# Recurrent block opened with three input branches in three pairs of PSUM banks

## Chip, cores and metric

The kernel runs on one Trainium2 chip. Eight cores each compute one of the eight sequences of the batch with the same program; they share nothing but the chip's memory. The metric is the device time of the slowest core, in microseconds (us).

## The reference

Two layers follow each other; each is a half-weighted SwiGLU feed-forward part, a mixer, and another half-weighted feed-forward part. The mixer of layer 0 is banded attention. The mixer of layer 1, which the change touches, is a recurrent block on 2048 positions and 1024 channels:

```python
xb, gate = jnp.split(h @ w_in, 2, axis=-1)
xb = causal_depthwise_conv(xb, conv_w, conv_b)          # width 4
r = jax.nn.sigmoid(block_diag_linear(xb, w_a, b_a))
i = jax.nn.sigmoid(block_diag_linear(xb, w_x, b_x))
log_a = -LRU_C * r * jax.nn.softplus(-lam)
a = jnp.exp(log_a)
u = jnp.sqrt(-jnp.expm1(2.0 * log_a)) * (i * xb)
_, hseq = lax.associative_scan(_lru_combine, (a, u), axis=1)
y = hseq * jax.nn.gelu(gate)
return y @ w_out
```

## The kernel before

Everything stays in on-chip memory; activations are kept with channels on the 128 partitions. Each engine has its own program in a fixed order written out by hand, and semaphores tie the orders together. `claim(bank, event)` on TensorE (PE) waits until the last reader of a PSUM bank is done. There are eight banks of 128x512 float32; `psA` is banks 0 and 1, `psB` 2 and 3, `psC` 4 and 5, `psD` 6 and 7.

The recurrent block is cut into 16 units: unit k holds the 128 channels of chunk c = k // 2 and the positions of half k % 2 (1024 of them, computed as two halves of 512). For a unit the engines do the following.

- PE, `xb(k)` (L656, L653): the recurrence branch, 16 bf16 matmuls of 512 columns into a pair of banks, `XB_BANK[k]`: `psD` for unit 1 and `psA` for all others. `gm(k)` (L659): the gate branch, 16 more, into `psB` or `psC`. `block_diag(k)` (L662 to L671): two pairs of float32 products, one pair per half of 512, always through banks 6 and 7.
- ScalarE (ACT), `tap(k)` (L1026, L1027): the first tap of the convolution, out of PSUM; for an odd unit three one-column instructions first, which start from the `halo` that the even unit left. `gates(k)` (L1036, L1038): four tanh of 512 columns, out of banks 6 and 7. `decay2(k)` (L1047) and `decay(k)` (L1051): exponentials of 1024. `root(k)` (L1055): the square root. `gelu(k)` (L1011): out of the gate branch's pair.
- VectorE (DVE), `conv(k)` (L1339, and L1343 to L1347 for the halo of an even unit): the other three taps. Its end, the event `v_conv` of k, frees the unit's pair of banks and lets `block_diag(k)` go. `mul1(k)` (L1353), `clamp(k)` (L1357), `scan(k)` (L1365): the recurrence over 1024 positions; the odd unit's scan starts from the even unit's last value.
- GpSimd (POOL), `mul2(k)` (L1627): the product that the scan reads, after `root(k)` and `mul1(k)`. `gated(k)` (L1634): scan times gelu.

`xc`, `thx` and `Ab` are rings of three buffers by unit, `tha` one of four, and `halo` a single buffer. `tap(3)` waits for `mul1(0)`, since both use `xc[0]`.

The opening is spread over two places. `head(4, ...)` runs within the last tile of the feed-forward part ahead of the block, while the last squares are summed into `psD` (L417), the mean square becomes a factor (ACT L848, L857), and DVE writes the last eight pieces of `h` (L1156): there PE issues both halves of `xb(0)`, then `gm(0)`, then the first half of `gm(1)`. `lru()` then goes on with the second half of `gm(1)`, `xb(1)`, and a loop over c:

```python
for c in range(NCH):
    if c + 1 < NCH: xb(u0 + 2)
    block_diag(u0)
    block_diag(u1)
    if c + 1 < NCH: xb(u1 + 2)
    if c > 0: gm(u0); gm(u1)
```

ACT's loop is `tap(u0 + 2)`, gates and decays of both units with `tap(u1 + 2)` between them, two roots, two gelus. DVE's is the two scans of the chunk before, `conv(u0 + 2)`, `mul1` and `clamp` of both units, `conv(u1 + 2)`. After the loop come the output projection (L679), the additions to x (L1375) and the norm for the next part.

Of the kernel before, what the change touches and what calls it, by code (L numbers as in the profile page):

```python
# [6 lines left out]
F32 = mybir.dt.float32  # L7
BF16 = mybir.dt.bfloat16
AF = mybir.ActivationFunctionType
# [5 lines left out]
NCH = 8  # L15
# [178 lines left out]
class Mem:  # L194
    def __init__(self, nc):
# [64 lines left out]

        self.off = 0
        self.bd = [self.take([128, 2, 128], F32) for _ in range(2)]
        self.halo = [self.take([128, 4], F32)]
        self.carry = self.take([128, 4], F32)
        wide = [self.slots[:, 8 + j, :].bitcast(F32) for j in range(2)]
        wide += [self.take([128, H], F32) for _ in range(6)]
# [131 lines left out]
def pe_program(m, s, eng):  # L398
# [257 lines left out]
    def xb(k, halves=(0, 1)):  # L656
        branch(k, 0, XB_BANK[k], ("v_conv", k), "m_xb", halves)

    def gm(k, halves=(0, 1)):  # L659
        branch(k, 128, 2 + 2 * (k % 2), ("a_gelu", k), "m_gm", halves)  # L660
# [20 lines left out]
            ins.then_inc(*s.inc("m_lo", t, c))  # L681

    def lru():
        gm(1, (1,))
        xb(1)
        for c in range(NCH):
            u0, u1 = 2 * c, 2 * c + 1
            if c + 1 < NCH:
                xb(u0 + 2)
            block_diag(u0)  # L690
            block_diag(u1)
            if c + 1 < NCH:
                xb(u1 + 2)
            if c > 0:
                gm(u0)
                gm(u1)
        banks = [0, 1, 6, 7, 2, 3, 4, 5]
        for c in range(NCH):
            lru_out(0, c, banks[c], range(0, 7))
        for c in range(NCH):  # L700
            lru_out(0, c, banks[c], range(7, 8))
        moments = []
        for t in range(1, NT):

            moments += [("none",)] * (12, 0, 4)[t - 1] + norm_moments(t - 1)
            if t < NT - 1:
                for c in range(NCH):
                    lru_out(t, c, c % 4, range(8))
                    for _ in range(2):
                        if moments:  # L710
                            moment(5, moments.pop(0))
                    moment(5, ("collect", t, c))
            else:
                for what in last_tile(moments, True):
                    if what[0] == "chunk":
                        lru_out(t, what[1], what[1] % 4, range(8))
                    else:
                        moment(5, what)


    def head(stage, piece):
        if stage in FFN_OF_STAGE:
            f = FFN_OF_STAGE[stage]
            if piece == 1:
                up(f, 0, 0)
            elif piece == 2:
                gate(f, 0, 0)
                up(f, 0, 1)
            elif piece == 3:
                gate(f, 0, 1)  # L730
                up(f, 0, 2)
                gate(f, 0, 2)
        elif stage == 1:
            if piece == 1:
                qk(0, 0, 0, 0, 0)
                qk(0, 0, 0, 0, 1)
            elif piece == 2:
                qk(0, 0, 1, 1, 0)
                qk(0, 0, 1, 1, 1)
                qk(0, 1, 0, 2, 0)  # L740
                qk_sum(0, 0, 0, 4)
                qk(0, 1, 0, 2, 1)
            elif piece == 3:
                qk(0, 1, 1, 3, 0)
                qk_sum(0, 0, 1, 5)
                qk(0, 1, 1, 3, 1)
                for which in range(2):
                    qk(0, 2, which, which, 0)
                    qk_sum(0, 1, which, 4 + which)
                    qk(0, 2, which, which, 1)  # L750
        elif stage == 4:
            if piece == 1:
                xb(0, (0,))
            elif piece == 2:
                xb(0, (1,))
                gm(0)
            elif piece == 3:
                gm(1, (0,))

    def ffn_rest(f):  # L760
        up(f, 0, 3)
# [29 lines left out]

XB_BANK = [6 if k == 1 else 0 for k in range(NU)]

LW_GROUP = (0, 1, 1, 2, 2, 3, 3, 4)
LW_LAST = (0, 2, 4, 6, 7)
# [6 lines left out]
def act_program(m, s, eng):  # L804
# [208 lines left out]
    def tap(k):  # L1013

        c = k // 2
        if k >= 3:
            act.wait_ge("v_mul1", k - 3)
        act.wait_ge("m_xb", k, 1)
        xc, src, w = m.xc[k % 3], m.pair[XB_BANK[k] // 2], m.cvcol(CV_CW + 3 * 8 + c)
        lo = 0  # L1020
        if k % 2 == 1:

            act.wait_ge("v_conv", k - 1)
            lo = 3
            for f in range(lo):
                act.go(eng.activation(out=xc[:, f:f + 1], in_=src[:, f:f + 1], func=AF.Identity, scale=w, bias=m.halo[0][:, f:f + 1]))  # L1026
        act.go(eng.activation(out=xc[:, lo:H], in_=src[:, lo:H], func=AF.Identity, scale=w, bias=m.cvcol(CV_CB + c))).then_inc(*s.inc("a_tap", k))  # L1027

    def gates(k, halves=(0, 1)):
# [26 lines left out]

    def lru():
        tap(0)
        tap(1)
        for c in range(NCH):  # L1060
            u0, u1 = 2 * c, 2 * c + 1
            if c + 1 < NCH:
                tap(u0 + 2)
            gates(u0)
            gates(u1, (0,))
            decay2(u0)
            gates(u1, (1,))
            decay2(u1)
            decay(u0)
            if c + 1 < NCH:  # L1070
                tap(u1 + 2)
            decay(u1)
            root(u0)
            root(u1)
            gelu(u0)
            gelu(u1)
        for c in range(NCH):
            moment(5, ("collect", 0, c))
        moments = []
        for t in range(1, NT):  # L1080

            moments += [("none",)] * (12, 0, 4)[t - 1] + norm_moments(t - 1)
            if t < NT - 1:
                for c in range(NCH):
                    for _ in range(2):
                        if moments:
                            moment(5, moments.pop(0))
                    moment(5, ("collect", t, c))
            else:
                for what in last_tile(moments, True):  # L1090
                    moment(5, what)
# [50 lines left out]
def dve_program(m, s, eng):  # L1142
# [184 lines left out]
    def conv(k):  # L1327
        c, mh = k // 2, k % 2
        cw = [m.cvcol(CV_CW + j * 8 + c) for j in range(4)]
        cb = m.cvcol(CV_CB + c)  # L1330
        xc, src = m.xc[k % 3], m.pair[XB_BANK[k] // 2]
        for j in (2, 1, 0):
            sh = 3 - j
            if j == 2:
                dve.wait_ge("a_tap", k)
            else:
                dve.wait_ge("v_conv", k, j + 1)
            key = (k,) if mh == 1 and j == 0 else (k, j)
            dve.go(eng.scalar_tensor_tensor(out=xc[:, sh:H], in0=src[:, 0:H - sh], scalar=cw[j], in1=xc[:, sh:H], op0=ALU.mult, op1=ALU.add)).then_inc(*s.inc("v_conv", *key))  # L1339
        if mh == 0:  # L1340

            halo = m.halo[0]
            dve.go(eng.tensor_scalar(out=halo[:, 0:3], in0=src[:, H - 3:H], scalar1=cw[0], scalar2=cb, op0=ALU.mult, op1=ALU.add)).then_inc(*s.inc("v_halo", k, 0))  # L1343
            dve.wait_ge("v_halo", k, 0)
            dve.go(eng.scalar_tensor_tensor(out=halo[:, 0:2], in0=src[:, H - 2:H], scalar=cw[1], in1=halo[:, 0:2], op0=ALU.mult, op1=ALU.add)).then_inc(*s.inc("v_halo", k, 1))
            dve.wait_ge("v_halo", k, 1)
            dve.go(eng.scalar_tensor_tensor(out=halo[:, 0:1], in0=src[:, H - 1:H], scalar=cw[2], in1=halo[:, 0:1], op0=ALU.mult, op1=ALU.add)).then_inc(*s.inc("v_conv", k))  # L1347
# [28 lines left out]

    def lru():
        conv(0)
        conv(1)
        for c in range(NCH):  # L1380
            u0, u1 = 2 * c, 2 * c + 1
            if c > 0:
                scan(u0 - 2)
                scan(u1 - 2)
            if c + 1 < NCH:
                conv(u0 + 2)
            mul1(u0)
            clamp(u0)
            mul1(u1)
            clamp(u1)  # L1390
            if c + 1 < NCH:
                conv(u1 + 2)
        scan(NU - 2)
        scan(NU - 1)
        banks = [0, 1, 6, 7, 2, 3, 4, 5]
        for c in range(NCH):
            lru_add(0, c, banks[c])
        moments = []
        for t in range(1, NT):

            moments += [("none",)] * (12, 0, 4)[t - 1] + norm_moments(t - 1)
            if t < NT - 1:
                for c in range(NCH):
                    lru_add(t, c, c % 4)
                    for _ in range(2):
                        if moments:
                            moment(5, moments.pop(0))
                    moment(5, ("collect", t, c))
            else:
                for what in last_tile(moments, True):  # L1410
                    if what[0] == "chunk":
                        lru_add(t, what[1], what[1] % 4)
                    else:
                        moment(5, what)
# [451 lines left out]
```

## Time and profile before

| what | value |
|---|---|
| time, median of 3 runs | 2545.87 us (2544.02 to 2547.89) |
| the profiled execution's own time | 2547.79 us |
| its span on the slowest core (core 6) | 2546.3 us |
| spans of the other seven cores | 2538.5 to 2543.5 us |
| PE busy on core 6 | 2458.9 us, 97% of the span |
| DVE, ACT, POOL busy | 1141.0, 806.6 and 453.3 us |
| weight loads of the branches (`wa<-lru_win`, 8 of 512 KB) | 5.3 us to landing, median |
| the recurrent block's rounds on core 6 | about 1825 to 2035 us |

The span is the time from the first to the last instruction of a core. Starts in the rows below are microseconds from the start of that core's span. A busy PE is not a PE at its peak: the page counts a matmul from its issue to its modelled end, so that neighbours overlap. PEclk is the clock granted to TensorE as a share of the full 2.4 GHz.

### The profile page before, as it was taken

The numbers are of one execution on the slowest core, as the hardware profiler recorded it, in microseconds if no ns is written. First come the engines' busy times: TensorE is split into PE (matmuls) and PEld (weight loads), VectorE is DVE, ScalarE is ACT, GpSimd is POOL, SyncE is SP. The second block draws the span as 40 slices with busy tenths as digits, with TensorE's granted clock in tenths as the row PEclk, the third lists the DMA queues.
The fourth block names the chain that finished last, engine by engine and source line by source line (L and its number), as shares of the span: only waits on it lengthen the run. The fifth ranks groups of instructions, "written<-read, shape, count | busy, mean of one in ns | idle before, by whom it ended". The sixth has DMA issues, their size and how long they took to land.

```text
span 2546.3 us, 29690 instructions; the slowest of 8 cores (2538.5 to 2546.3 us)
## 1 busy us (share of the span) xinstructions
PE 2458.9 (97%) x11758; PEld 1101.2 (43%) x11990; DVE 1141.0 (45%) x1803; ACT 806.6 (32%) x1189; POOL 453.3 (18%) x459
## 2 busy tenths in 40 slices
PE   6999999989999999999999999999989999999999
PEld 2444444444443344444444444444433344444444
DVE  3243242646667643242345234243678762433423
ACT  5101102567778420101133110102488741011010
POOL 0100002422222710000032000002334551000000
PEclk9999999999999999999999999999999999999999
DMA  6512212111011132213112312211111114122123
GB/s 162 83 26 45 42 26 42 25 21 34 18 22 26 26 52 49 42 27 57 25 17 45 64 30 38 50 25 26 25 23 32 29 26 83 26 46 40 27 46 116
DMA packets 56090, 105.80 MB, mean 42 GB/s; under 512 B 4624, under 2 KB 5776, under 8 KB 55952
## 3 DMA queue, kind: packets, MB, share of 16 engines
q0 software_dynamic: 44288, 83.90, 19.9%
q1 hardware_dynamic: 11664, 19.99, 2.6%
q8 instruction: 95, 1.56, 0.3%
q14 instruction: 43, 0.35, 0.0%
HBM read 179.37 MB, written 8.39 MB: 74 GB/s over the span
## 4 chain that ended last, share of the span: by engine, by line
PE 85%; DVE 5%; issue 4%; ACT 3%; POOL 2%; DMA 2%; SPq 0%; POOLq 0%; ACTq 0%; DVEq 0%; another core or an unknown queue 0%
PE psC L467 24%; PE psB L456 24%; PE psA L448 24%; PE psD L517 3%; PE psD L536 2%; PE psC L575 1%; DVE scr L1365 1%; PE psD L588 1%; PE psC L579 1%; POOL scr L1627 1%; DMA x<-xT 1%; DMA wa<-attn_win 1%; DVE act L1339 1%; PE psB L559 1%; PE psA L559 1%
## 5 line engine op out<-in xcount | busy, mean ns | idle before, releaser
L448 PE MATMUL psA<-h,wa 128*128 128x512 bf16 x2764 | 665.2, 380 | 7.6 <-DVE h L1156 4.5
L456 PE MATMUL psB<-h,wa 128*128 128x512 bf16 x2755 | 660.9, 380 | 3.2
L1171 DVE TENSOR_TENSOR act<-scr,psB 128x512 bf16<-128x512 bf16 x352 | 242.1, 688 | 941.1 <-PE psB L456 903.2
L878 ACT ACTIVATE scr<-psA 128x512 bf16<-128x512 f32 x352 | 210.3, 597 | 1387.1 <-PE psA L448 1378.4
L467 PE MATMUL psC<-act,wb 128*128 128x512 bf16 x2758 | 611.6, 379 | 3.1
L1180 DVE SCALAR_TENSOR_TENSOR x<-psC,x 128x512 f32<-128x512 f32 x512 | 354.5, 693 | 219.0 <-PE psC L467 217.0
L448 PEld LDWEIGHTS psA<-h,wa 128*128 128x128 bf16 x2816 | 275.8, 98 | 342.5 <-DVE h L1156 11.3
L456 PEld LDWEIGHTS psB<-h,wa 128*128 128x128 bf16 x2816 | 276.0, 98 | 333.6 <-issue 2.9
L467 PEld LDWEIGHTS psC<-act,wb 128*128 128x128 bf16 x2816 | 274.3, 98 | 334.1 <-DVE x L1180 74.4
L1495 POOL DMA_DIRECT2D wa<-ffn_win x88 | 62.6, 712 | 1050.6 <-PE psB L456 957.5
L1156 DVE SCALAR_TENSOR_TENSOR h<-x,cv,psD 128x512 bf16<-128x512 f32 x160 | 112.2, 741 | 34.4 <-ACT psD L857 34.4
L1517 POOL TENSOR_TENSOR scr<-scr 128x512 f32<-128x512 f32 x84 | 107.5, 1280 | 88.8 <-ACT scr L843 86.3
L1495 POOL DMA_DIRECT2D wb<-ffn_wout x88 | 48.0, 552 | 406.5 <-PE psC L467 405.9
L517 PE MATMUL psD<-h,wa 128*128 128x512 bf16 x431 | 106.4, 380 | 4.4 <-ACT rstd L934 2.4
L1575 POOL TENSOR_TENSOR sqr<-scr 128x512 bf16<-128x512 f32 x56 | 59.8, 1067 | 221.4 <-DVE scr L1221 215.1
L536 PE MATMUL psD<-wa,h 128*128 128x256 bf16 x512 | 67.9, 280 | 13.3 <-DMA wa<-attn_win 8.1
L843 ACT ACTIVATE scr<-x 128x512 f32<-128x512 f32 x80 | 50.3, 631 | 78.6 <-DVE x L1180 71.9
L653 PE MATMUL psA<-h,wa 128*128 128x512 bf16 x233 | 55.0, 386 | 16.0 <-DVE scr L1347 9.6
L536 PEld LDWEIGHTS psD<-wa,h 128*128 128x128 bf16 x512 | 49.1, 100 | 30.5 <-DMA wa<-attn_win 8.9
L517 PEld LDWEIGHTS psD<-h,wa 128*128 128x128 bf16 x448 | 38.9, 98 | 50.1 <-issue 11.5
L959 ACT ACTIVATE wb<-psB 128x1024 bf16<-128x1024 f32 (+3 forms) x51 | 48.1, 943 | 31.8 <-PE psB L559 31.7
L1255 DVE TENSOR_TENSOR wb<-wb,scr 128x512 bf16<-128x512 bf16 (+1 forms) x102 | 43.6, 428 | 28.0 <-ACT wb L959 27.7
(210 smaller groups left out, 1831.4 us busy)
## 6 DMA issues: line engine op xcount, KB each, us to landing
wa<-ffn_win POOLq DMA_DIRECT2D x88, 512.0 KB, 5.3
wb<-ffn_wout POOLq DMA_DIRECT2D x88, 256.0 KB, 5.8
x<-xT SPq DMA_DIRECT2D x32, 256.0 KB, 15.1
outT<-x SPq DMA_DIRECT2D x32, 256.0 KB, 2.8
wa<-attn_win POOLq DMA_DIRECT2D x8, 768.0 KB, 8.7
wa<-lru_win POOLq DMA_DIRECT2D x8, 512.0 KB, 5.3
scr<-bias_tab SPq DMA_DIRECT2D x8, 256.0 KB, 4.4
wb<-attn_wout POOLq DMA_DIRECT2D x6, 256.0 KB, 4.7
```

What stands on the lines that cost most here:

```text
L448: ins = pe.go(eng.matmul(m.bank[b], w[:, kc, 0:128], m.h[:, kc, cols(t)], start=kc == 0, stop=kc == NCH - 1))
L456: ins = pe.go(eng.matmul(m.bank[2 + b], w[:, kc, 128:256], m.h[:, kc, cols(t)], start=kc == 0, stop=kc == NCH - 1))
L467: ins = pe.go(eng.matmul(m.bank[b], m.wb[k][:, c * 128:(c + 1) * 128], m.slots[:, k, cols(t)], start=j == rows[0], stop=j == rows[-1]))
L517: ins = pe.go(eng.matmul(m.bank[bank], w[:, kc, which * 128:(which + 1) * 128], m.h[:, kc, cols(t)], start=kc == 0, stop=kc == NCH - 1))
L536: ins = pe.go(eng.matmul(m.bank[bank][:, 0:256], m.h[:, kc, kt * 128:(kt + 1) * 128], w[:, lo:hi + 1:hi - lo, kc * 384 + 256:kc * 384 + 38 ...
L878: act.go(eng.activation(out=m.sg[b], in_=m.bank[b], func=AF.Silu)).then_inc(*s.inc("a_silu", f, j, t))
L1156: dve.go(eng.scalar_tensor_tensor(out=m.h[:, c, cols(t)], in0=m.x[:, c, cols(t)], scalar=m.cvcol(CV_GAIN + n * 8 + c), in1=m.bank[norm_ban ...
L1171: dve.go(eng.tensor_tensor(out=m.slots[:, j % NSLOT, cols(t)], in0=m.sg[b], in1=m.bank[2 + b], op=ALU.mult)).then_inc(*s.inc("v_prod", f, ...
L1180: dve.go(eng.scalar_tensor_tensor(out=x, in0=m.bank[4 + c % 2], scalar=0.5, in1=x, op0=ALU.mult, op1=ALU.add)).then_inc(*s.inc("v_xadd", * ...
L1495: return eng.dma_start(out=dst, in_=src, max_dma_last_dim=4096)
L1517: pool.go(eng.tensor_tensor(out=total, in0=total, in1=tmp[c % 2], op=ALU.add)).then_inc(*s.inc("g_add", n, t, c))
L1575: pool.go(eng.tensor_tensor(out=dst, in0=raw, in1=raw, op=ALU.mult)).then_inc(*s.inc("g_sq", p, t, which))
```

## The change

The three first recurrence branches get a pair of banks each: unit 0 `psA`, unit 2 `psB`, unit 1 `psC`. They are issued in the order 0, 2, 1, the second and third in place of the gate branches of units 0 and 1. ACT and DVE take them in the same order. `xb(3)`, `tap(3)` and `conv(3)` move to between the work of unit 0 and that of unit 1, and the first two gate branches behind `block_diag(1)`. Since units 0 and 2 now both leave a halo before unit 1 has read its own, there are two halo buffers (64 bytes more of on-chip memory). No instruction is added or dropped; rounds 1 to 7 keep their order.

```diff
-        self.halo = [self.take([128, 4], F32)]
+        self.halo = [self.take([128, 4], F32) for _ in range(2)]
...
     def lru():                                  # PE
-        gm(1, (1,))
-        xb(1)
-        for c in range(NCH):
+        xb(1, (1,))
+        block_diag(0)
+        xb(3)
+        block_diag(1)
+        gm(0)
+        gm(1)
+        for c in range(1, NCH):
...
-            if c > 0:
-                gm(u0)
-                gm(u1)
+            gm(u0)
+            gm(u1)
...
             elif piece == 2:                    # PE, head(4, ...)
                 xb(0, (1,))
-                gm(0)
+                xb(2)
             elif piece == 3:
-                gm(1, (0,))
+                xb(1, (0,))
...
-XB_BANK = [6 if k == 1 else 0 for k in range(NU)]
+XB_BANK = [0, 4, 2] + [0] * (NU - 3)
...
     def lru():                                  # ACT
         tap(0)
+        tap(2)
         tap(1)
-        for c in range(NCH):
+        gates(0)
+        decay2(0)
+        decay(0)
+        tap(3)
+        gates(1)
+        decay2(1)
+        decay(1)
+        root(0)
+        root(1)
+        gelu(0)
+        gelu(1)
+        for c in range(1, NCH):
...
     def lru():                                  # DVE
         conv(0)
+        conv(2)
         conv(1)
-        for c in range(NCH):
+        mul1(0)
+        clamp(0)
+        conv(3)
+        mul1(1)
+        clamp(1)
+        for c in range(1, NCH):
             u0, u1 = 2 * c, 2 * c + 1
-            if c > 0:
-                scan(u0 - 2)
-                scan(u1 - 2)
+            scan(u0 - 2)
+            scan(u1 - 2)
```

## Rows read from the trace of the kernel before

**Rows 1.** The page: the engines' busy time, and the chain's shares.

```profile
PE 2458.9 (97%) x11758; PEld 1101.2 (43%) x11990; DVE 1141.0 (45%) x1803; ACT 806.6 (32%) x1189; POOL 453.3 (18%) x459
...
PE 85%; DVE 5%; issue 4%; ACT 3%; POOL 2%; DMA 2%; SPq 0%; POOLq 0%; ACTq 0%; DVEq 0%; another core or an unknown queue 0%
```

**Rows 2.** The chain in order of time, 1800 to 2060: start, us, what.

```profile
1864.05 2.36 POOL scr L1627
...
1887.41 2.37 POOL scr L1627
1889.80 4.43 DVE wb L1365
...
1902.76 7.86 issue
1910.66 2.36 POOL scr L1627
```

**Rows 3.** Timeline of the opening, core 6: start, us, instructions [idle before <-releaser].

```profile
1834.17 3.92 DVE L1339 SCALAR_TENSOR_TENSOR act<-psA,cv,act 128x1023 f32<-128x1023 f32 x3
1836.07 3.62 PE L653 MATMUL psD<-h,wa 128*128 128x512 bf16 x15
1838.57 0.22 DVE L1347 SCALAR_TENSOR_TENSOR scr<-psA,cv,scr 128x1 f32<-128x1 f32 x1
...
1839.79 0.84 ACT L1026 ACTIVATE act<-psD,scr,cv 128x1 f32<-128x1 f32 x3 [9.21 <-PE psD L653]
1840.51 1.21 ACT L1027 ACTIVATE act<-psD,cv 128x1021 f32<-128x1021 f32 x1
1841.75 3.92 DVE L1339 SCALAR_TENSOR_TENSOR act<-psD,cv,act 128x1023 f32<-128x1023 f32 x3 [2.97 <-ACT act L1027]
1844.40 1.28 ACT L1036 ACT_TABLE_LOAD   x1
1845.82 1.10 PE L669 MATMUL psD<-act,scr 128*128 128x512 f32 x2 [2.67 <-DVE act L1339]
...
1848.29 1.91 PE L669 MATMUL psD<-act,scr 128*128 128x512 f32 x2
1850.00 1.19 PE L671 MATMUL psD<-act,scr 128*128 128x512 f32 x2
1850.24 0.69 ACT L1036 ACTIVATE wb<-psD,dc 128x512 f32<-128x512 f32 x1 [1.02 <-PE psD L669]
```

**Rows 4.** Timeline of ACT and PE in round 1, core 6.

```profile
1870.70 0.68 ACT L1036 ACTIVATE wb<-psD,dc 128x512 f32<-128x512 f32 x1
1871.43 1.12 PE L669 MATMUL psD<-scr 128*128 128x512 f32 x2 [0.16 <-ACT wb L1036]
1873.46 0.69 ACT L1038 ACTIVATE scr<-psD,dc 128x512 f32<-128x512 f32 x1 [0.17 <-PE psD L671]
...
1883.71 1.25 ACT L1051 ACTIVATE wb<-wb,dc 128x1024 f32<-128x1024 f32 x1
1884.98 1.28 ACT L1055 ACT_TABLE_LOAD   x1
1886.27 1.06 ACT L1055 ACTIVATE wb<-wb 128x1024 f32<-128x1024 f32 x1
```

**Rows 5.** A stretch of core 6: us, busy PE, PEld, DVE, ACT, POOL, clock, DMA.

```profile
1846.90:1850.30 3.40, 3.40 (x6) 1.25 (x5) 3.18 (x5) 1.44 (x3) 0.00 (x0) 0.50 0.00 0
```

**Rows 6.** Timeline of POOL, core 0, 1800 to 1900: its first two products.

```profile
1856.43 4.66 POOL L1627 TENSOR_TENSOR scr<-scr 128x1024 f32<-128x1024 f32 x2 [50.78 <-ACT scr L1055]
1881.10 2.35 POOL L1627 TENSOR_TENSOR scr<-scr,wb 128x1024 f32<-128x1024 f32 x1 [10.46 <-ACT wb L1055]
```

**Rows 7.** Timeline of PE, core 0: xb(4).

```profile
1856.94 6.32 PE L653 MATMUL psA<-h,wa 128*128 128x512 bf16 x16 [6.12 <-DVE act L1339]
```

**Rows 8.** Timeline of core 6 at the end of the block.

```profile
2008.43 1.12 PE L669 MATMUL psD<-scr 128*128 128x512 f32 x2 [1.74 <-ACT wb L1036]
...
2034.60 0.61 PE L679 MATMUL psA<-act,scr 128*128 128x512 bf16 x2 [1.32 <-POOL act L1634]
```

More of the change, by code:

```diff
@@ L1025, in tap @@
             for f in range(lo):
-                act.go(eng.activation(out=xc[:, f:f + 1], in_=src[:, f:f + 1], func=AF.Identity, scale=w, bias=m.halo[0][:, f:f + 1]))
+                act.go(eng.activation(out=xc[:, f:f + 1], in_=src[:, f:f + 1], func=AF.Identity, scale=w, bias=m.halo[c % 2][:, f:f + 1]))
         act.go(eng.activation(out=xc[:, lo:H], in_=src[:, lo:H], func=AF.Identity, scale=w, bias=m.cvcol(CV_CB + c))).then_inc(*s.inc("a_tap", k))
@@ L1340, in conv @@
         if mh == 0:
-            halo = m.halo[0]
+            halo = m.halo[c % 2]
             dve.go(eng.tensor_scalar(out=halo[:, 0:3], in0=src[:, H - 3:H], scalar1=cw[0], scalar2=cb, op0=ALU.mult, op1=ALU.add)).then_inc(*s.inc("v_halo", k, 0))
```

## The prediction

> **What bounds the kernel now.** The page comes first: PE is busy for 97% of the span, and 85% of the chain that ended last is PE [rows 1]. So outside the mixers a moved instruction is worth nothing unless PE gets less to do, and this change gives it none. The question is the recurrent block, where the chain of waits, read in order of time, is another one: it hardly touches PE. It returns to POOL's `mul2` of an even unit every 23.25 us (1887.41 to 1910.66; the later rounds repeat it) [rows 2]. One turn is `mul2` 2.37, `scan` of the even unit 4.43, `scan` of the odd unit, `conv` of the next even unit with its halo, and then a stretch that this view calls "issue". The timelines resolve that stretch: `conv` frees the pair of banks, `xb` of the next odd unit refills it, and ACT does `tap`, `decay`, a table load and `root`, which lets the next `mul2` go [rows 2, 4]. It is a loop of latencies with PE waiting inside it. Rounds 1 to 7 keep their order, so they should keep their 23.25 us, and the change is worth what it moves the first `mul2(0)`, now at 1864.05 [rows 2]. Last, the end of the block: PE waits there for ACT (1.74 us) and for POOL's `gated` (1.32 us) [rows 8]. It has nothing of its own that would hold the end in place, so I let an earlier chain arrive at the end undiminished.
>
> **What the opening costs now.** `block_diag(0)` could have started at 1838.79, when `conv(0)` with its halo was done (1838.57 + 0.22), but it uses banks 6 and 7, which hold `xb(1)` until `conv(1)` ends at 1845.67; it starts at 1845.82, after 2.67 us of idle PE [rows 3]. Then PE's granted clock is 0.50 from 1846.9 to 1850.3, the lower level, 1.2 GHz [rows 5]. The pairs of both units, then `xb(3)`, `tap(3)`, `decay(1)`, a load and `root(0)` follow one behind the other and bring `mul2(0)` to 1864.05.
>
> **The new opening, step by step.** All times are core 6's, with durations of the rows.
>
> 1. PE: the three branches take the slots of `xb(0)`, `gm(0)` and `gm(1)`, 3.46 us each. The last, `xb(1)`, ends near 1836.2, where the row at 1836.07 begins [rows 3], so `xb(2)` starts two slots earlier, at 1829.2. Weights and `h` are the same that `gm` needed, except chunk 1's weights, wanted about 10 us earlier than now. POOL had issued them before its idle of 50.78 us, which on core 0 began at 1805.65 [rows 6]; core 0 is 7.6 us ahead of core 6, so its `xb(2)` wants them near 1821.5, 16 us later, against a median landing of 5.3. I cost this at 0. SP's loads of the block-diagonal weights are not moved either.
> 2. DVE: `conv(0)` is bound by the norm ahead of it and starts at 1834.17 as now [rows 3]. Its end stays at 1838.79. `conv(2)` takes 4.54 (1834.17 to 1838.57, and about 0.14 to the next instruction) to 1843.25, `conv(1)` 3.92 to 1847.15, and `mul1(0)`, one DVE pass over 1024 columns as each third of `conv`'s 3.92 is, at most 1.3 more; I take 1.2, to 1848.35.
> 3. ACT: `tap(1)` now waits for `v_conv` of unit 0. With 0.14 for the signal (`conv(1)`'s end at 1845.67 to 1845.82 on PE) it starts at 1838.93, and takes 0.72 (1839.79 to 1840.51) and 1.22, to 1840.87. The first tanh needs a table load. Today it starts at 1844.40, while PE still waits for `conv(1)`, and is covered; now nothing covers it: 1.29, to 1842.16 [rows 3, 4]. PE does the first pair of `block_diag(0)` under it.
> 4. `gates(0)` at the full clock: from the first tanh to the last 2.76 (1870.70 to 1873.46), and 0.57 to the next instruction (estimated, for the issue of one tanh behind another) [rows 4]: `decay2(0)` at 1845.5, `decay(0)` at 1846.65, done 1847.8. PE's second pair starts 0.73 after the first tanh (1870.70 to 1871.43) and takes 1.9 at the full clock, to 1844.8, and `xb(3)` takes 3.62: 1848.4. So three things meet at `tap(3)`: ACT free at 1847.8, `mul1(0)` at 1848.35, `xb(3)` at 1848.4. It starts at 1848.4, and whichever of the three is late delays all.
> 5. `tap(3)` holds ACT for 1.8 (0.72 + 1.1), to 1850.2. `conv(1)` and the first pair of `block_diag(1)` are ready by then. `gates(1)` 3.33 to 1853.55, `decay2(1)` 1.15, `decay(1)` 1.27 with the step to the load (1883.71 to 1884.98), load 1.29, and 1.14 from `root(0)` to `mul2(0)` (1886.27 to 1887.41) [rows 2, 4]. Sum: 1858.4. The gain is 1864.05 - 1858.4 = 5.65 us.
> 6. What is late next: nothing in round 1. `gm(0)`, `gm(1)` and `xb(4)` are 10.4 us of PE work behind `block_diag(1)`, from about 1853.4, ending at 1863.8, where the two gelus end near 1863. `tap(4)` stood 1.1 before the tanh at 1870.70 [rows 4], at 1869.6, so it gains as much. The idle of 6.1 us ahead of `xb(4)` [rows 7] is gone. Queued on ACT behind `tap(3)`'s wait are the gates of unit 1, and DVE's `conv(3)` and `mul1(1)` behind them; these are in the sum. The halo buffer costs nothing: 64 bytes, same instructions.
>
> **The clock, from both sides.** PE now idles from 1836.2 to 1838.93, 2.7 us, about as long as the 2.67 us after which core 6 went to the lower level [rows 3, 5]. So I expect one such stretch again, some 7 us earlier. If it falls on the first pair of `block_diag(0)` it is hidden under `tap(1)` and the table load, and costs 0. If it reaches the second pair, from 1842.9, the pair takes 1.95 to its tanh and 1.71 to the next product (1848.29 to 1850.24 and to 1850.00) [rows 3] where at the full clock a product is out after about 1.1 [rows 4], which puts `xb(3)` 1.5 late, and with some of its own matmuls at that level `tap(3)` 1.85 late. So 0 to 1.85; I take 1.0: on core 6 the lower level began at 1846.9, 1.1 us after the idle stretch's end, and the like of it would here reach from 1840.0 to 1843.4, into the second pair's first half us; on a core where it begins with the first product it would be over before that. Gain: 5.65 - 1.0 = 4.65 us.
>
> **A rule weighed against the row.** The load that step 3 uncovers cost 1.28, and the next instruction started 1.29 after it [rows 4]. The Trainium skill (ScalarE: Activation LUTs, What ACT_TABLE_LOAD costs) adds a drain of about 1.38 us to each switch, 2.66 in all. The trace shows no such gap behind the load, and none ahead of it: `decay` ends at 1884.96, the load starts at 1884.98 [rows 4]. By this section of the Trainium skill the uncovered load would take 1.37 us more out of the gain.
>
> **The sum.** The profiled execution's own time is 2547.79, 1.5 above its span, and 1.92 above the median of the runs. 2547.79 - 4.65 = 2543.1 for it, and 2545.87 - 4.65 = 2541.2 at the median.
>
> **Rivals.**
>
> - More than that: on core 0 the first two `mul2` of even units stand 24.67 us apart, not 23.3, since its `xb(4)` after the long idle took 6.32 us and not 3.62 [rows 3, 6, 7]. With that idle gone, such a core gains 1.4 more: up to 7.05, and 2538.8. Against it: the slowest core, 6, had 23.36 there [rows 2], and the metric is its time. It holds where another core is slowest. Chance 0.16.
> - No change: the lead is given back by the end of the block, because PE's queue, or a weight load, is what holds it. PE's 1.74 and 1.32 us of waiting there [rows 8] speak against it; they would bound what passes at 3.1 if the waits did not move with the chain. 2543 to 2546. Chance 0.12.
> - Slower, by the clock alone: PE's lower level lasts beyond the second pair of `block_diag(0)` through `xb(3)`, `block_diag(1)`, `gm(0)`, `gm(1)` and `xb(4)`. `xb(3)` from 1846.3 takes at least 6.3, as core 0's `xb(4)` [rows 7], so `tap(3)` is 4.3 late, `gates(1)` adds 1.5, and the gain of 5.65 is used up; that is where it decides. The three branches behind them, from 1859, last to 1878, and `tap(4)` is some 8 us later than now: 2554. Against it: core 6's lower stretch ended at 1850.3 while PE was at work without a break [rows 5], and from 1844.8 on PE has no long idle here either. Chance 0.06.
> - Less than forecast, by ACT: a table load that no wait covers costs about its own length once more, 1.28, for what it has to let finish first. 4.65 - 1.28 = 3.4, so 2542.5. The load of round 1, uncovered too, shows no such cost [rows 4]. Chance 0.04. It is the drain of the Trainium skill (ScalarE: Activation LUTs, What ACT_TABLE_LOAD costs).
>
> **How the numbers follow.** Likeliest, 0.62: a gain between 3.8 and 5.65 by the clock's two ends, 2540.2 to 2542.1, with 2541.2 as the forecast. 0.2% of the time, about what a measurement of this kernel can tell from no change, is 5.1 us, which lies inside that interval. I put 0.24 of the 0.62 beyond it, as the other cores gain more than core 6. Faster: 0.24 + 0.16 = 0.40. Same: 0.38 + 0.12 + 0.04 = 0.54. Slower: 0.06. The range reaches from the first rival's full gain with 1.6 us for the spread of the runs, whose lowest is 1.85 below their median (2537.2), to no change with 1.1 (2547.0); beyond it lie the slower case and the unlikely ends.
>
> **What the changed profile would show.** Right: `block_diag(0)` 0.1 us after the halo of `conv(0)`; a table load straight behind `tap(1)`; `tap(3)` released by `xb(3)` or `mul1(0)` 9.8 to 11.7 us after the halo's end; `mul2(0)` 19.6 to 21.5 after it, where it is 25.3 now (1838.79 to 1864.05) [rows 2, 3]; no idle before `xb(4)`; rounds of 23.25 us. Wrong: a lower clock on `xb(3)` throughout, `tap(4)` waiting long for `xb(4)`, a first round longer than 23.4, or a wait at the end of the block longer by what the opening gained.

## The result and the profile after

The changed kernel takes 2539.46 us, where the kernel before took 2545.87 us, each the median of 9 of its 12 runs: 6.4 us less. The other three of each ran in a slower state, which every kernel here shows in some of its runs, and all ratios below leave such runs out. The ratio is 0.9975, with a 95% interval of 0.9966 to 0.9983. A second comparison of the same two kernels, below, gave 0.9981 (0.9970 to 0.9992), or 4.8 us. So the change makes the kernel faster by 0.2 to 0.25%, about the bound that the prediction had set for telling it from no change, and by somewhat more than the 4.65 us forecast.

The page of the changed kernel, first its share by engine, then the chain's, against [rows 1]:

```profile
PE 2472.2 (97%) x11990; PEld 1100.2 (43%) x11990; DVE 1139.8 (45%) x1803; ACT 806.2 (32%) x1189; POOL 452.9 (18%) x459
...
PE 85%; DVE 6%; issue 3%; ACT 2%; POOL 2%; DMA 1%; SPq 0%; POOLq 0%; ACTq 0%; DVEq 0%
```

Nothing there tells the kernels apart; the PE row differs by matmul records that the first trace lacks. The chain of waits in order of time shows that the rounds kept their length, against [rows 2] (start, us, what; core 3, now the slowest):

```profile
1856.73 2.35 POOL scr L1647
1859.10 4.45 DVE scr L1380
...
1879.97 2.38 POOL scr L1647
1882.38 4.43 DVE wb L1380
...
1895.35 7.86 issue
1903.24 2.37 POOL scr L1647
```

`mul2` is L1647 now. From 1856.73 to 1879.97 it is 23.24 us, then 23.27. What moved is the opening. POOL has nothing to compute from the loads' issue to `mul2(0)`, so its idle time ahead of `mul2(0)` measures the opening; it begins 12.0 us before the start of `xb(0)`'s first half on each core and kernel quoted here. Before it was 50.78 us on core 0 [rows 6], and up to 50.95 on the others. Now, POOL's timeline of core 0 and of core 7:

```profile
1853.73 4.66 POOL L1647 TENSOR_TENSOR scr<-scr 128x1024 f32<-128x1024 f32 x2 [46.95 <-ACT scr L1058]
...
1876.98 2.35 POOL L1647 TENSOR_TENSOR scr<-scr,wb 128x1024 f32<-128x1024 f32 x1 [9.04 <-ACT wb L1058]
```

```profile
1854.48 4.66 POOL L1647 TENSOR_TENSOR scr<-scr 128x1024 f32<-128x1024 f32 x2 [45.15 <-ACT scr L1058]
```

I call the time from `xb(0)`'s start to `mul2(0)` the lead-in. It is 38.77 on core 6 before (1825.28 to 1864.05), 34.92 on core 0 now (1818.81 to 1853.73), 33.13 on core 7 (1821.35 to 1854.48). Read the same way from the timelines of all eight cores, in us:

| mean of 8 cores | before | after | difference |
|---|---|---|---|
| start of `xb(0)` | 1819.27 | 1818.80 | -0.47 |
| lead-in | 38.79 | 34.67 | -4.12 |
| round 1, `mul2(0)` to `mul2(2)` | 24.22 | 23.25 | -0.97 |
| rounds 2 to 7, to `mul2(14)` | 135.45 | 135.27 | -0.18 |
| from there to the end of the span | 523.62 | 523.42 | -0.20 |

The block gives 5.27 us, and nothing is given back behind it. The 0.47 us of the first row lies ahead of all that the change moves. That mean was also 1817.84 in a run whose opening is the old one (`e2_before_gap_filled`), so I count it as spread and not as gain. The lead-in after is 34.74 to 35.02 on seven cores and 33.13 on core 7. The timelines show why. Core 7, at the full clock from the second pair of products on:

```profile
1834.91 1.84 PE L669 MATMUL psD<-act,scr 128*128 128x512 f32 x2 [2.61 <-DVE scr L1362]
1835.62 1.21 ACT L1030 ACTIVATE act<-psC,cv 128x1021 f32<-128x1021 f32 x1
1836.54 1.91 PE L671 MATMUL psD<-act,scr 128*128 128x512 f32 x2
1836.85 1.28 ACT L1039 ACT_TABLE_LOAD   x1
1838.15 0.69 ACT L1039 ACTIVATE wb<-psD,dc 128x512 f32<-128x512 f32 x1
...
1838.89 1.13 PE L669 MATMUL psD<-act,scr 128*128 128x512 f32 x2 [0.43 <-ACT wb L1039]
...
1839.30 3.91 DVE L1354 SCALAR_TENSOR_TENSOR act<-psC,cv,act 128x1023 f32<-128x1023 f32 x3
...
1840.71 3.62 PE L653 MATMUL psA<-h,wa 128*128 128x512 bf16 x16
...
1844.49 0.84 ACT L1029 ACTIVATE act<-psA,scr,cv 128x1 f32<-128x1 f32 x3 [0.63 <-DVE scr L1368]
```

Core 0, where the second pair runs at the lower level:

```profile
1836.33 2.08 PE L669 MATMUL psD<-act,scr 128*128 128x512 f32 x2 [1.10 <-ACT wb L1039]
...
1838.20 1.91 PE L671 MATMUL psD<-act,scr 128*128 128x512 f32 x2
...
1839.90 3.74 PE L653 MATMUL psA<-h,wa 128*128 128x512 bf16 x15
...
1843.75 0.84 ACT L1029 ACTIVATE act<-psA,scr,cv 128x1 f32<-128x1 f32 x3 [0.65 <-PE psA L653]
```

`tap(3)` (L1029) is released by DVE's `mul1(0)` on core 7, 23.14 us after `xb(0)`'s start, and by PE's `xb(3)` on core 0, 24.94 after it. The view by stretches gives core 0's clock there (us, busy PE, PEld, DVE, ACT, POOL, clock, DMA):

```profile
1833.40:1840.20 6.80, 5.70 (x8) 1.74 (x7) 6.59 (x9) 4.16 (x6) 0.00 (x0) 0.50 0.00 0
1840.20:1845.00 4.80, 4.75 (x19) 2.13 (x18) 2.29 (x3) 4.15 (x7) 0.00 (x0) 1.00 0.00 0
```

It is twice as long as the stretch of [rows 5], and so on six cores. On core 7 it lasts from 1835.2 to 1838.6 and is over before the second pair; on core 3 it is as short but begins only at 1840.6 and catches that pair and `xb(3)`. Where the stretch began thus goes with the lead-in: 13.8 us after `xb(0)`'s start on core 7, 14.2 to 14.7 on the six cores, 18.6 on core 3.

At the end of the block, the two waits of [rows 8] stand as before, 1.73 and 1.32 us, on core 3:

```profile
2001.02 1.12 PE L669 MATMUL psD<-scr 128*128 128x512 f32 x2 [1.73 <-ACT wb L1039]
...
2027.19 0.61 PE L679 MATMUL psA<-act,scr 128*128 128x512 bf16 x2 [1.32 <-POOL act L1654]
```

### The profile page after: what moved, and what is told of

It reads as the page before. It is cut to its first block, busy times and chain, and to the rows that moved or that the text cites. A ratio compares the mean times of both kernels' runs of the same rounds, so it can differ in the third digit from the quotient of the medians.

```text
span 2537.5 us, 29923 instructions; the slowest of 8 cores (2533.0 to 2537.5 us)
## 1 busy us (share of the span) xinstructions
PE 2472.2 (97%) x11990; PEld 1100.2 (43%) x11990; DVE 1139.8 (45%) x1803; ACT 806.2 (32%) x1189; POOL 452.9 (18%) x459
## 3 DMA queue, kind: packets, MB, share of 16 engines
q0 software_dynamic: 44288, 83.90, 20.2%
## 4 chain that ended last, share of the span: by engine, by line
PE 85%; DVE 6%; issue 3%; ACT 2%; POOL 2%; DMA 1%; SPq 0%; POOLq 0%; ACTq 0%; DVEq 0%
PE psC L467 24%; PE psB L456 24%; PE psA L448 24%; PE psD L517 4%; PE psD L536 2%; PE psC L575 2%; DVE scr L1380 1%; PE psD L588 1%; PE psC L579 1%; DVE act L1354 1%; DVE h L1171 1%; POOL scr L1647 1%; PE psB L559 1%; DMA x<-xT 1%; PE psA L559 1%
## 5 line engine op out<-in xcount | busy, mean ns | idle before, releaser
L456 PE MATMUL psB<-h,wa 128*128 128x512 bf16 x2816 | 667.8, 380 | 0.0
L517 PEld LDWEIGHTS psD<-h,wa 128*128 128x128 bf16 x448 | 38.9, 98 | 50.1 <-issue 11.5
```

Of the source, the lines that this page charges most:

```text
L456: ins = pe.go(eng.matmul(m.bank[2 + b], w[:, kc, 128:256], m.h[:, kc, cols(t)], start=kc == 0, stop=kc == NCH - 1))
L517: ins = pe.go(eng.matmul(m.bank[bank], w[:, kc, which * 128:(which + 1) * 128], m.h[:, kc, cols(t)], start=kc == 0, stop=kc == NCH - 1))
```

## The experiments

The theory from here on has three parts. At the full clock the opening is worth 5.65 us, as worked out ahead. The lower clock after PE's idle takes back what core 0 and core 7 differ by. The rest of the gain is the idle of 6.1 us ahead of `xb(4)`, gone with its own lower clock. Each rival is named with its run.

**PE kept busy ahead of `block_diag(0)`.** 13 matmuls whose result is overwritten:

```diff
         xb(1, (1,))
+        fill(13)        # ones by h, 512 columns each, into bank 6
         block_diag(0)
```

> The changed kernel with 13 more bf16 matmuls (ones by h, 512 columns, into bank 6, overwritten afterwards by block_diag(0)) between xb(1) and block_diag(0), where PE idles 2.6 us. In the changed kernel the time from xb(0)'s start to mul2(0) is 34.7 to 35.0 us on seven cores and 33.13 on one. Theory (the lower clock after that idle costs 1.6 to 1.9 us on the path): 33.1 to 33.3 on all eight, the time 1 to 2 us below the changed kernel's (0.9965 to 0.997 of the kernel before). Rival (the lateness comes from the path's other waits, DVE's conv(1) and mul1(0) or ACT): still 34.7 to 35.0 on most cores, no change of the time.

Ratio 0.9971 (0.9956 to 0.9985), which doesn't tell it from the changed kernel. Lead-in 33.11 to 33.12 on three cores, which show no lower clock in the opening, and 34.73 to 34.77 on five. The lateness goes with the clock on every core, but my remedy was half of one: on those five the lower level begins 18 us after `xb(0)`'s start, behind the second idle, the 2.0 us in which PE waits for the first tanh. On core 1:

```profile
1829.67 2.97 PE L677 MATMUL psD<-h,ones 128*128 128x512 bf16 x13
...
1836.39 1.59 PE L669 MATMUL psD<-act,scr 128*128 128x512 f32 x2 [1.98 <-ACT wb L1046]
...
1837.78 1.91 PE L671 MATMUL psD<-act,scr 128*128 128x512 f32 x2
```

**The idle ahead of `xb(4)` filled, in the kernel before.**

```diff
             if c + 1 < NCH:
                 xb(u1 + 2)
+            if c == 0:
+                fill(26)
```

> The kernel before with 26 more bf16 matmuls into bank 6 (results unused) behind xb(3), where PE idles 6.1 us ahead of xb(4). There the first two mul2 of even units stand 23.31 to 24.92 us apart. Theory (the lower clock on xb(4) is what stretches round 1 on five of eight cores): 23.25 to 23.4 on all eight, with xb(0) to mul2(0) unchanged at 38.77; 0.3 to 1.5 us less time, 0.9994 to 0.9999. Rival (round 1 is stretched by block_diag(2) or gm, whatever the clock): spacings stay at 24.5 to 24.9 on some cores.

Round 1 is 23.25 to 23.27 us on all eight cores, from 23.31 to 24.92, with the lead-in at 38.77 to 38.84. The mean of round 1 falls by 0.96 us; by the change it falls by 0.97. The time's ratio, 0.9991 (0.9980 to 1.0002), can't show so little by itself. Core 3's `xb(4)` takes 3.61 where core 0's took 6.32 [rows 7]:

```profile
1849.55 5.78 PE L677 MATMUL psD<-h,ones 128*128 128x512 bf16 x26
1855.85 3.61 PE L653 MATMUL psA<-h,wa 128*128 128x512 bf16 x16 [0.53 <-DVE act L1347]
```

**The banks alone.**

```diff
-XB_BANK = [6 if k == 1 else 0 for k in range(NU)]
+XB_BANK = [4 if k == 1 else 0 for k in range(NU)]
     def lru():                          # PE
-        gm(1, (1,))
-        xb(1)
+        xb(1, (1,))
...
             if c > 0:
                 gm(u0)
-                gm(u1)
+            gm(u1)
...
-                gm(1, (0,))             # head, piece 3
+                xb(1, (0,))
```

> The kernel before with only the banks changed: xb(1) goes to the pair of banks of gm(1) (its slot in the opening as well), gm(1) comes behind xb(3), and units keep the order 0, 1, 2, 3 with one halo buffer. If the wait of block_diag(0) for conv(1) were the whole cost, xb(0) to mul2(0) would fall from 38.77 to about 33 to 35, as in the changed kernel. My theory: the first tanh now waits for xb(2), tap(2) and an uncovered table load and comes about 1.9 us earlier than before, so 35.2 to 37.1; time 1 to 3 us below the kernel before.

Lead-in 37.16 to 37.19 on all cores, 1.6 us less than before and just above my interval. The lower level, from 14 us after `xb(0)`'s start, now falls on `xb(2)`, which `tap(2)` waits for. On core 0 it took 5.30 us and not 3.62:

```profile
1831.34 5.30 PE L653 MATMUL psA<-h,wa 128*128 128x512 bf16 x16 [2.69 <-DVE scr L1346]
```

Round 1 takes 23.6 to 23.7. Seven cores then lose 1.7 us in round 2 (136.9 us for rounds 2 to 7, the eighth 135.25): the idle there is 2.02 us on core 1, where the changed kernel has 1.61 (core 3), and on those seven the branch behind it runs at the lower level. Core 5 of the kernel before had lost the same 1.7 us there, behind 2.22 us of idle, which is about the 0.18 of the table. The idle alone does not settle it: the eighth core of this run idled 2.02 us too, and cores 3, 4 and 7 of the kernel before 2.21 to 2.22, and none of them fell. Core 1 of this run:

```profile
1896.40 5.31 PE L653 MATMUL psA<-h,wa 128*128 128x512 bf16 x16 [2.02 <-DVE scr L1346]
```

In all 0.9 us by the means; ratio 0.9992 (0.9982 to 1.0002). As the kernel runs, freeing banks 6 and 7 brings little by itself, 1.6 of the lead-in's 4.1 us; most of the change's worth comes with the order. Part of that is the clock. With the 1.7 us that it added to `xb(2)` taken off, the banks alone would bring about 3.3 us, which is an estimate: no core of this run kept the full clock there.

**Unit 3 back behind unit 1's gates.**

```diff
         block_diag(0)                   # PE
-        xb(3)
         block_diag(1)
+        xb(3)
...
         gates(0)                        # ACT
-        decay2(0)
-        decay(0)
-        tap(3)
-        gates(1)
+        gates(1, (0,))
+        decay2(0)
+        gates(1, (1,))
         decay2(1)
+        decay(0)
+        tap(3)
         decay(1)
...
-        conv(3)                         # DVE
         mul1(1)
         clamp(1)
+        conv(3)
```

> The changed kernel, but with xb(3), tap(3) and conv(3) back behind the products and gates of unit 1 as in the kernel before; banks and the order 0, 2, 1 stay. Theory (xb(3) and tap(3) between the two units save the time in which ACT waits for conv(1) and the wait for xb(3) at the end): mul2(0) comes 2 to 3 us later than in the changed kernel, 35.7 to 37.5 after xb(0)'s start. Rival (only the freed banks count, the place of unit 3 is free): 33.1 to 35.0 as in the changed kernel.

34.85 to 34.87 on seven cores and 36.52 on one; mean 35.07, only 0.4 later than the changed kernel's 34.67. My 2 to 3 us was wrong as a statement on the kernel as it runs, and the rival is nearer. Against the full-clock 33.13 the place costs 1.73. So the alternation of the two units is worth 1.7 us at the full clock, and the lower clock takes nearly all of it from seven cores of the changed kernel. Here it takes nothing from seven: they stand at 34.86 whether the lower stretch is 3.4 us (three cores) or 6.8 (four), since PE waits for `conv(1)` anyway, 2.40 us on core 0 and 0.6 to 0.7 us on the four, and starts unit 1's products 21.9 us after `xb(0)`'s start on all of them. Ratio 0.9982 (0.9971 to 0.9992).

**`xb(3)` cut in two around the second pair.**

```diff
-        block_diag(0)
-        xb(3)
+        block_diag(0, (0,))
+        xb(3, (0,))
+        block_diag(0, (1,))
+        xb(3, (1,))
```

> The changed kernel with xb(3) cut in two on PE: its first half of 512 between the two pairs of block_diag(0), where PE idles 2.0 us until ACT's first tanh, its second half behind them. In the changed kernel PE's clock is at the lower level for 6.8 us on six cores, through the second pair and into xb(3), and tap(3) waits up to 1.5 us for xb(3). Theory (that wait is what keeps seven cores at 34.7 to 35.0 from xb(0)'s start to mul2(0)): only half of xb(3) is left behind the second pair, tap(3) falls back to DVE's mul1(0), and the lead-in is 33.1 to 33.8 on all cores; time 1 to 1.7 us below the changed kernel. Rival (the half branch ahead of the second pair delays the gates by as much as it saves): 34.5 to 35.5.

33.11 to 33.55 on seven cores, as the theory said, and 33.98 on one, above it. Two cores show no lower clock in the opening, and on the six others it begins 13.9 to 14.8 us after `xb(0)`'s start and lasts 3.4 us, nowhere 6.8. On the one at 33.98 the lower level comes back later, 27 us after `xb(0)`'s start, and its round 1 and rounds 2 to 7 are 0.8 and 1.6 longer. Mean lead-in 33.48, the block 0.9 less than the changed kernel's; ratio 0.9977 (0.9965 to 0.9989), which doesn't separate the two.

**The cut and the 13 matmuls together.**

> The split of xb(3) together with the 13 unused matmuls in the 2.6 us idle before block_diag(0). With both idle stretches filled the clock should not fall in the opening on any core. Theory: 33.1 on all eight cores, and not less, since DVE's mul1(0) (behind conv(2) and conv(1)) and ACT's decay(0) then hold tap(3). Rival (PE is still the last to arrive): under 32.5, as xb(3) ends 1.7 us earlier.

33.11 to 33.13 on all eight cores, and no lower clock in the opening on any: core 0 from 1829.00 to 1850.00 has 1.00 throughout, where the changed kernel had 0.50 for 6.8 us.

```profile
1829.00:1850.00 21.00, 18.27 (x67) 7.47 (x65) 19.06 (x22) 14.49 (x21) 0.00 (x0) 1.00 0.02 7
```

Without the lower clock nothing separates the eight cores, and the three cores of the first run that kept the clock gave the same 33.1. And 33.1 is a floor: `xb(3)` ended 1.7 us ahead of DVE's `mul1(0)` on core 0, and nothing came of it, for DVE holds `tap(3)`. Ratio 0.9972 (0.9959 to 0.9984).

**The table load ahead of `tap(1)`.**

```diff
         tap(2)
+        act.go(eng.activation(out=m.halo[1][:, 3:4], in_=m.dccol(0), func=AF.Tanh))
         tap(1)
```

> The changed kernel with a one-column tanh on ACT ahead of tap(1), so that the table load of 1.28 us lies under the wait for conv(0) and not on the path. Theory (three things meet at tap(3), and DVE's mul1(0) is one of them): at the full clock the lead-in stays at 33.1; on cores at the lower clock the second pair starts 1.2 us earlier and the lead-in falls by up to 1.2, to 33.5 to 34.9. Rival (the uncovered load is simply on the path): 1.2 to 1.3 us off every core, 31.9 and 33.5 to 33.8. If an uncovered load cost a drain of 1.4 us as well, 2.6 off.

33.11 to 33.14 on all eight cores. The rival is out: the load is not on the path at the full clock, since DVE is. My interval for the other cores was too cautious. The lower level is there on seven cores, but only for 3.4 us: PE's second pair now follows the first without an idle, so the clock is back for `xb(3)`, and `tap(3)` waits for DVE. The stretch begins 13.3 to 14.8 us after `xb(0)`'s start, on five of the seven as late as where it lasted 6.8 us in the changed kernel. This run and the cut show that the second idle is what doubled it. Core 0:

```profile
1836.81 0.70 ACT L1039 ACTIVATE wb<-psD,dc 128x512 f32<-128x512 f32 x1
1837.98 1.58 PE L669 MATMUL psD<-act,scr 128*128 128x512 f32 x2
...
1840.25 3.62 PE L653 MATMUL psA<-h,wa 128*128 128x512 bf16 x16
...
1844.59 0.84 ACT L1029 ACTIVATE act<-psA,scr,cv 128x1 f32<-128x1 f32 x3 [1.18 <-DVE scr L1369]
```

Ratio 0.9976 (0.9966 to 0.9986).

**All of it, and DVE's order changed.** The table ahead, the cut, the fill, and:

```diff
         conv(0)                         # DVE
-        conv(2)
         conv(1)
         mul1(0)
         clamp(0)
-        conv(3)
+        conv(2)
         mul1(1)
         clamp(1)
+        conv(3)
```

> Split xb(3), both idle stretches filled, the table load ahead, and DVE's order conv 0, 1, mul1(0), conv 2, mul1(1), conv 3 in place of conv 0, 2, 1, mul1(0), conv 3, mul1(1), which takes conv(2)'s 4.5 us from ahead of mul1(0). Theory (with PE, the table and DVE all moved, tap(3) starts about 2.2 us earlier): lead-in 30.9 to 31.2 on all cores; round 1 stretches from 23.25 to 23.6 to 24.2, since gm(0) now waits for conv(2) and xb(4) arrives later against mul2(0); time 3 us below the changed kernel, 0.9963 of the kernel before. Rival (something else, the output of conv(1) or the gates of unit 1, holds the path): lead-in 32.5 to 33.1.

A miss on both sides: lead-in 37.6 to 37.9, round 1 up to 23.92, ratio 0.9994 (0.9984 to 1.0004). I had overlooked a wait. `tap(3)` starts from the halo that `conv(2)` leaves, and `conv(2)` now stands behind `mul1(0)`. Core 3's ACT waits 4.16 us for it, and PE 6.26. Behind that idle PE's clock is at the lower level for 6.8 us on all eight cores, which is in the 37.9 too:

```profile
1848.68 0.22 DVE L1372 SCALAR_TENSOR_TENSOR scr<-psB,cv,scr 128x1 f32<-128x1 f32 x1
1848.94 0.84 ACT L1038 ACTIVATE act<-psA,scr,cv 128x1 f32<-128x1 f32 x3 [4.16 <-DVE scr L1372]
...
1851.50 2.08 PE L669 MATMUL psD<-act,scr 128*128 128x512 f32 x2 [6.26 <-ACT wb L1048]
```

That explains the order 0, 2, 1 after all: both `conv(2)` and `mul1(0)` must be done before `tap(3)`, and `conv(1)` before the gates of unit 1.

**The changed kernel and the early table, side by side.**

> The changed kernel once more, unaltered, beside the next one. If the lead-in of 34.7 to 35.0 us from xb(0)'s start to mul2(0) on most cores, and 33.1 on those whose clock came back before the second pair, belong to the kernel and not to one execution, the same two values come again, with round 1 at 23.25 and the rounds after it at 135.25. Time 0.9970 to 0.9980 of the kernel before.

> The changed kernel with the one-column tanh ahead of tap(1) again: 33.1 us on all eight cores, so 1.2 to 1.6 us (0.05 to 0.06%) less than the changed kernel beside it, 0.9965 to 0.9976 of the kernel before. Rival (the even 33.1 of its first run was luck of that execution): some cores at 33.5 to 35.

The changed kernel: 33.11 to 33.12 on three cores, 34.73 to 35.16 on five, mean 34.23; round 1 at 23.24 to 23.27. Both levels come again, on other cores: which one a core gets is not a property of the core. It goes again with the place of the lower stretch: from 13.8 to 14.0 us after `xb(0)`'s start and 3.4 us long on the three cores, from 14.2 to 15.0 and 6.8 long, or from 18.5 and 3.4 long, on the five. The early table: 33.11 to 33.13 on all eight, again. The ratios, 0.9981 (0.9970 to 0.9992) and 0.9975 (0.9964 to 0.9985), lie in the expected order, the first 0.0001 above its range, but don't separate. So the early table, one instruction of one column, is the simplest form of this opening that gave 33.1 on all eight cores: 1.1 to 1.6 us ahead of the change by the traces, which is below what the time itself can show.

## Why the prediction was nearly right

The time fell within the range, and the direction is that of the forecast. The forecast was 4.65 us, the measured difference 6.4 (4.3 to 8.7 by the interval), and the class I had held likeliest, no difference above 0.2%, is not what the first comparison shows.

- **The steps 1 to 5** hold where the clock is full from the second pair on. Against `xb(0)`'s start, with the sum's times less 1825.28 and core 7's less 1821.35: first products 13.65 predicted and 13.56 measured; table load 15.59 and 15.50; first tanh 16.88 and 16.80; `decay2(0)` 20.2 and 20.1; `tap(3)` 23.12 and 23.14; gates of unit 1 24.9 and 24.95; the load ahead of `root(0)` 30.69 and 30.69; `mul2(0)` 33.12 and 33.13. The gain of 5.65 us is what such a core shows, and what all eight show with the clock kept or the table early. One sign was added up wrongly: by these steps `tap(3)` starts 9.6 us after the halo's end, 11.5 with the clock's full price, and not 9.8 to 11.7. It did at 9.63 on core 7 and 11.44 on core 0.
- **The three that meet at `tap(3)`** do: DVE releases it on core 7, PE on core 0. An early table, or an early `xb(3)` at the full clock, leaves DVE's 33.1.
- **The clock's price** was bounded nearly rightly, 0 to 1.85, and taken too low: 1.0, where the lead-in is later than 33.13 by 1.6 to 1.9 on seven of eight cores, 1.54 in the mean. In the second execution it is 1.1 in the mean and 2.0 on the latest core, above the bound. I had expected one lower stretch as long as that of [rows 5]. On six cores it was twice as long, because PE idles a second time between the pairs, which I had priced at nothing. That idle is 2.0 us where the first pair ran at the full clock (core 3) and 0.75 to 1.28 us on those six cores, whose first pair ended later.
- **The other step that was mis-sized** is that core 6 is the slowest, so that only its 23.36 us for round 1 count. Its place came with a late start of `xb(0)`, 1825.28, which was 1818.03 in the changed kernel's execution, when core 3 was slowest. With the slowest core differing between executions, the mean over the cores is the fair term. Round 1 gives 0.97 us there; the sum had nothing for it, and the rest stood in a rival of 0.16. 5.65 - 1.54 + 0.97, and 0.18 in the later rounds, make 5.26, the 5.27 of the table. So the 4.65 came close partly by luck: the clock was priced 0.5 too low, and round 1 with the later rounds, 1.15 together, was left out.
- **The end of the block** passed the lead on: its two waits did not change, and the remainder of the span differs by 0.20 us.
- **The load that nothing covers** took 1.28 us. It started at 1836.85, 0.02 after `tap(1)` ended (1835.62 + 1.21), and the tanh came 1.30 behind its start, at 1838.15. That the early load took nothing off a full-clock core says nothing on a drain, since DVE holds `tap(3)` there; these rows do. They agree with the 1.28 us of the Trainium skill (ScalarE: Activation LUTs, What ACT_TABLE_LOAD costs) and leave no room for the drain that it adds.
- **The slower case** did not come: `xb(3)` ended at the full clock even on core 0, with 3.74 us.

Open: what makes `xb(0)` start between 1812 and 1825 us on different cores and executions was not tried, and it moves the slowest core by more than this change.

## What to carry to other kernels

Where engines wait for each other in a loop, cost a change of the opening by the loop's first event, and follow every engine up to the first place where several meet; the latest of them alone sets the price, and moving another brings nothing. A short idle of PE can cost more than itself if matmuls on the path come right behind it: count each idle, not only the longest, and put ready work (half a branch) or an early table load where it shortens them. Before an order of work is changed, list every buffer that the moved instruction reads, the small ones too.

## What the runs showed of the hardware

- Behind idles of 2.0 us PE went from 2.4 to 1.2 GHz on five of eight cores with the first idle filled, and on seven of eight in round 2 of the banks-only kernel (1.96 to 2.24 us there). In round 1 of the kernel before with its long idle filled, idles of 2.22 to 2.45 us ahead of `xb(5)` were followed by it on no core. Behind the 1.4 to 1.9 us of the changed kernel's rounds it was not seen. So the length of one idle did not decide it alone. The Trainium skill (TensorE: Matmul & The Clock Gate, Part 1) has it that the full clock is granted for activity and taken back without it; the trace agrees, with 0.50 for 6.8 us on core 0 and 1.00 throughout once both idles were filled.
- The same kernel gave lead-ins of 33.1 and 34.7 to 35.2 us on different cores, and on other cores in another execution, by where the lower stretch began: from 13.8 to 14.0 us after `xb(0)`'s start for the one, from 14.2 us on for the other.
- A float32 product of 512 columns took 1.02 to 1.13 us at 2.4 GHz and 1.91 at 1.2 GHz; 16 bf16 matmuls of 512 columns 3.62, and 6.32 mostly at the lower level [rows 7].
